# A decoder layer on eight cores: result columns as plain row halves, the rotation table loaded ahead of the constants, and new orders of issue

### Which function is being tuned?

```python
u = rmsnorm(h, g_mix[i])
proj = jnp.einsum('bsd,de->bse', u, w_in[i])
mq, mk, mv, dq, dk, dv, z = jnp.split(proj, offsets, axis=-1)
m_out = moba_attention(...)      # 8 heads of 64, causal, rotated q and k
d_out = diff_attention(...)      # 4 heads: softmax map minus lam times a second one
y = jnp.concatenate([m_out, d_out], axis=-1) * jax.nn.silu(z)
h = h + jnp.einsum('bse,ed->bsd', y, w_out[i])
pe = jnp.einsum('bsk,kd->bsd', p[i], w_ple[i])
gate = jax.nn.sigmoid(jnp.einsum('bsd,de->bse', rmsnorm(h, g_ple[i]), w_ple_gate[i]))
h = h + gate * pe
return rmsnorm(h, g_final)       # 512 tokens x 1024 columns, float32
```

### What does the change do?

The column block (n, b) now begins at column 512 b + 256 n. So partition half b holds 512 columns in a row of the result, and loads and stores of `xown`, `gfin` and `out` are one plain block for each partition half. Each of the two stores now needs both free halves. The columns of the output, gate and embedding weights are put in that order on the host, and `turned_gain` and the gate's waits follow it. The load of the rotation table goes ahead of that of the constants. The lists of TensorE, ScalarE and VectorE are reordered, and USES with them.

```diff
+            for t in range(ST):
+                sp.dma_start(rope_r[...], rope[:, 0:ROPE_DIM, t * P:(t + 1) * P]).then_inc(rope_in, 16)
             sp.dma_start(misc[:, :], w_all[NT, :, HEAD_COLS:HEAD_COLS + MISC_COLS]).then_inc(misc_in, 16)
             load_tile(4)
-            for t in range(ST):
-                sp.dma_start(rope_r[...], rope[:, 0:ROPE_DIM, t * P:(t + 1) * P]).then_inc(rope_in, 16)
...
-            for n in range(2):
-                sp.dma_start(xown[:, n, :], x_own[:, n * COLS:(n + 1) * COLS].rearrange("q (b c) -> b q c", b=2)).then_inc(xown_in, 16)
+            for b in range(2):
+                sp.dma_start(xown[b * OWN:(b + 1) * OWN, :, :], x_own[:, b * COLS:(b + 1) * COLS]).then_inc(xown_in, 16)
...
-                gains = g_final.rearrange("(n b c) -> n b c", n=2, b=2)[:, b, :]
+                gains = g_final[b * COLS:(b + 1) * COLS]
...
+            sp.wait_ge(f_out0, 1)
             sp.wait_ge(f_out1, 1)
-            sp.dma_start(out[:, COLS:].rearrange("q (b c) -> b q c", b=2), hg[:, 1, :]).then_inc(stored, 16)
+            sp.dma_start(out[:, COLS:], hg[OWN:P, :, :]).then_inc(stored, 16)
...
                 act.wait_ge(f_out0, 1)
-                act.dma_start(out[:, 0:COLS].rearrange("q (b c) -> b q c", b=2), hg[:, 0, :]).then_inc(stored, 16)
+                act.wait_ge(f_out1, 1)
+                act.dma_start(out[:, 0:COLS], hg[0:OWN, :, :]).then_inc(stored, 16)
...
-                pe_eng.wait_ge(ht_done, c // 2 + 1)
+                pe_eng.wait_ge(ht_done, c % 2 + 1)
...
             gate(0, 0)
             gate(1, 0)
-            gate(1, 1)
             turn_h(1)
+            gate(1, 2)
+            gate(0, 2)
             gate(0, 1)
-            gate(0, 2)
             gate(0, 3)
             gate(2, 0)
-            gate(1, 2)
+            gate(1, 1)
             gate(1, 3)
+            gate(2, 2)
             gate(2, 1)
-            gate(2, 2)
             gate(2, 3)
...
             gate_add(1)
+            gain_lower()
             f_add(0)
             f_add(1)
             gate_mul(2)
             gate_add(2)
             last_squares()
-            gain_lower()
             scale_upper()
...
-        return pair(w[:, n * COLS:(n + 1) * COLS], c)
+        return pair(w.reshape(-1, 2, 2, QW)[:, :, n, :].reshape(-1, COLS), c)
```

More of the change, by code:

```diff
@@ L34 @@
               "gate10 gate01 gate11 gate02 gate03 gate12 gate13")
-USES = tiles("k00 k01 k02 q00 q01 q02 q03 k03 z00 k10 z01 z02 z03 k11 q10 k12 q11 q12 q13 k13 z10 z11 z12 z13 v00 x00 "
-             "v01 v02 x01 x02 x03 v03 v10 v11 v12 out00 v13 ple00 ple10 out01 out10 out11 out02 out03 out12 out13 gate10 "
+USES = tiles("k00 k01 k02 q00 q01 q02 q03 k03 z00 k10 z01 z02 z03 k11 k12 q10 q11 q12 q13 k13 z10 z11 z12 z13 x00 x01 "
+             "x02 v00 x03 v01 v02 v03 v10 v11 v12 v13 ple00 ple10 out10 out00 out01 out02 out03 out11 out12 out13 gate10 "
              "gate00 gate11 gate01 gate02 gate03 gate12 gate13")
@@ L300, in _ @@
             load_x(8)
-            sp.dma_start(misc[:, :], w_all[NT, :, HEAD_COLS:HEAD_COLS + MISC_COLS]).then_inc(misc_in, 16)
-            load_tile(4)
             for t in range(ST):
@@ L305, in _ @@
                              rope[:, 0:ROPE_DIM, t * P:(t + 1) * P]).then_inc(rope_in, 16)
+            sp.dma_start(misc[:, :], w_all[NT, :, HEAD_COLS:HEAD_COLS + MISC_COLS]).then_inc(misc_in, 16)
+            load_tile(4)
             for j in range(5, 8):
@@ L608, in gate @@
                     last = two_halves(o, turned_h[:, kt, :], j, k, cols, kt == 0, kt == KT - 1)
-                if kt == KT - 1:
+                if c == ST - 1:
                     last.then_inc(gate_done, 1)
@@ L636, in _ @@
             keys(1, 0)
+            keys(1, 1)
+            own_chunk(1, 1)
+            own_turn(0)
             turn_keys(0)
-            own_turn(0)
-            keys(1, 1)
+            keys(1, 2)
+            score(0)
             turn_keys(1)
-            score(0)
-            own_chunk(1, 1)
             own_chunk(1, 2)
+            own_chunk(1, 3)
+            keys(1, 3)
             turn_keys(2)
-            own_chunk(1, 3)
-            keys(1, 2)
-            keys(1, 3)
             score(1)
             keys(1, 4)
-            own_chunk(2, 0)
             keys(1, 5)
             score(2)
+            own_chunk(2, 0)
+            own_chunk(2, 1)
+            turn_keys(3)
             turn_pair(0)
-            turn_keys(3)
-            own_chunk(2, 1)
+            keys(1, 6)
+            score(3)
             own_chunk(2, 2)
             own_chunk(2, 3)
-            score(3)
-            keys(1, 6)
             keys(1, 7)
-            turn_pair(1)
             own_chunk(3, 0)
             own_chunk(3, 1)
+            turn_pair(1)
             own_chunk(3, 2)
+            turn_keys(4)
             own_chunk(3, 3)
             weigh_tokens(0, 0)
+            own_turn(2)
+            turn_keys(5)
             weigh_tokens(0, 1)
-            own_turn(2)
             weigh_tokens(0, 2)
@@ L672, in _ @@
             weigh_tokens(1, 1)
-            turn_keys(4)
+            turn_keys(6)
             weigh_tokens(1, 2)
+            score(4)
+            own_turn(3)
             weigh_tokens(1, 3)
-            own_turn(3)
             weigh_tokens(2, 0)
-            turn_keys(5)
-            project_heads(0)
-            score(4)
             weigh_tokens(2, 1)
@@ L684, in _ @@
             weigh_tokens(3, 0)
-            project_heads(1)
-            turn_keys(6)
-            project_heads(2)
+            score(5)
             weigh_tokens(3, 1)
             weigh_tokens(3, 2)
+            project_heads(0)
             weigh_tokens(3, 3)
-            score(5)
+            turn_keys(7)
+            project_heads(1)
             values(0)
             score(6)
+            project_heads(2)
+            project_heads(3)
             turn_probs(4)
-            project_heads(3)
             values(1)
-            turn_keys(7)
             values(2)
+            turn_diff()
             turn_probs(5)
-            score(7)
             values(3)
@@ L703, in _ @@
             values(5)
-            turn_diff()
+            score(7)
             values(6)
+            values(7)
+            embed()
+            turn_probs(6)
+            mix_out(1, 0)
             mix_out(0, 0)
-            values(7)
-            turn_probs(6)
-            embed()
+            mix_out(0, 1)
+            turn_probs(7)
             weigh_values(4)
-            mix_out(0, 1)
             weigh_values(5)
-            turn_probs(7)
-            mix_out(1, 0)
-            mix_out(1, 1)
             weigh_values(6)
@@ L719, in _ @@
             mix_out(0, 3)
+            mix_out(1, 1)
             mix_out(1, 2)
@@ L915, in _ @@
             x_hi(2)
+            token_square(0)
             second_hi(0)
             x_hi(3)
-            token_square(0)
+            second_hi(1)
             x_hi(4)
+            x_hi(5)
             token_square(1)
             token_square(2)
-            second_hi(1)
             weights_hi(2)
-            x_hi(5)
             x_hi(6)
+            weights_hi(3)
             x_hi(7)
-            weights_hi(3)
             x_hi(8)
@@ L935, in _ @@
             table_copy()
+            own_copy(0)
             weights_hi(8)
-            own_copy(0)
             k_evict(0, 0)
@@ L941, in _ @@
             k_evict(0, 3)
+            weights_hi(11)
             q_round(0)
@@ L944, in _ @@
             k_round(1)
-            weights_hi(11)
             exponentials(0)
             weights_hi(13)
-            own_copy(1)
             weights_hi(15)
+            lambda_exps()
+            exponentials(1)
             weights_hi(23)
             weights_hi(24)
+            k_round(2)
+            own_copy(1)
+            z_gate(0)
+            scale_second(0)
             weights_hi(25)
[L953 to L957, removed]
             k_round(3)
             weights_hi(26)
+            maps_round(0)
             exponentials(2)
             exponentials(3)
-            maps_round(0)
             own_copy(2)
@@ L969, in _ @@
             maps_round(1)
+            k_round(4)
+            k_round(5)
             own_copy(3)
             q_round(1)
+            z_gate(1)
+            exponentials(4)
             weights_hi(32)
-            k_round(4)
-            k_round(5)
+            normalise(4)
+            k_round(6)
             weights_hi(33)
-            exponentials(4)
             weights_hi(35)
-            z_gate(1)
-            k_round(6)
-            normalise(4)
             exponentials(5)
-            exponentials(6)
+            k_round(7)
             heads_square()
             probs_copy(4)
+            weights_hi(37)
             normalise(5)
-            k_round(7)
+            exponentials(6)
+            exponentials(7)
             normalise(6)
[L988 to L991, removed]
             normalise(7)
@@ L995, in _ @@
             v_copy(2)
+            diff_copy()
             v_copy(3)
```

(72 more changed lines are left out.)

### Where does the old version spend its time?

How to read it: one execution, slowest core, us unless ns; L and a number is a source line. 1 busy time by engine, 2 the same in 40 slices (tenths; PEclk the granted TensorE clock), 3 DMA queues, 4 the chain that set the end, 5 groups by cost and what they waited for, 6 DMA issues and landing times.

```text
span 171.5 us, 2394 instructions; the slowest of 8 cores (151.1 to 171.5 us)
## 1 busy us (share of the span) xinstructions
PE 158.3 (92%) x934; PEld 122.9 (72%) x934; DVE 64.9 (38%) x140; ACT 62.4 (36%) x116; POOL 11.3 (7%) x25
## 2 busy tenths in 40 slices
PE   7999999999999999999999999999999999999100
PEld 6788688677857868687799988788887777568100
DVE  0546894314387291146431464332500001232600
ACT  3365950470378150557053342344004511112300
POOL 2000000763000000000000000010000000001100
PEclk9998888888888888888888888888888888888855
DMA  6799999999981699999990358833023000000001
GB/s 158 146 346 307 296 322 357 331 349 318 331 270 64 157 307 299 334 318 377 312 316 17 122 204 272 262 122 122 15 107 122 0 4 0 0 4 0 0 24 37
DMA packets 10873, 31.93 MB, mean 186 GB/s; under 512 B 1392, under 2 KB 2672, under 8 KB 10864
## 3 DMA queue, kind: packets, MB, share of 16 engines
q1 hardware_dynamic: 10014, 29.30, 53.3%
q0 software_dynamic: 576, 2.10, 3.6%
q10 hardware_dynamic: 274, 0.40, 0.6%
HBM read 31.53 MB, written 0.26 MB: 185 GB/s over the span
## 4 chain that ended last, share of the span: by engine, by line
PE 78%; DMA 7%; issue 4%; SPq 2%; DVE 1%; ACT 1%; POOLq 0%; POOL 0%
PE ow L474 10%; DMA landing<-in_w_all 7%; PE vb L387 6%; PE kb L388 5%; PE vb L388 5%; PE kb L391 5%; PE kb L387 5%; PE vb L391 5%; PE kb L474 3%; PE ow L443 3%; PE sc L474 3%; PE ou L461 3%; PE sc L516 1%; SPq L285 1%; PE vb L425 1%
## 5 line engine op out<-in xcount | busy, mean ns | idle before, releaser
L474 PE MATMUL ow<-landing,uown 128*64 128x256 f32 (+1 forms) x128 | 16.4, 408 | 0.0
L387 PE MATMUL vb<-store,usplit 128*128 128x512 f32 x32 | 14.7, 461 | 0.0
L1115 DVE CUSTOM_DVE_ANT_0 sc<-sc,mask 128x512 f32<-128x512 f32 x8 | 5.6, 700 | 22.1 <-PE sc L518 22.1
L388 PE MATMUL vb<-store,usplit 128*128 128x512 f32 x32 | 13.9, 433 | 0.0
L388 PE MATMUL kb<-store,usplit 128*128 128x512 f32 x32 | 13.9, 433 | 0.0
L391 PE MATMUL kb<-store,usplit 128*128 128x512 f32 x32 | 13.9, 433 | 0.0
L387 PE MATMUL kb<-store,usplit 128*128 128x512 f32 x32 | 13.9, 433 | 0.0
L391 PE MATMUL vb<-store,usplit 128*128 128x512 f32 x32 | 13.8, 433 | 0.0
L1019 DVE TENSOR_TENSOR store<-landing,store 128x1024 fp32r<-128x1024 f32 x10 | 12.1, 1220 | 3.9 <-ACT store L753 3.8
L474 PEld LDWEIGHTS ow<-landing,uown 128*64 128x64 f32 x128 | 9.4, 155 | 5.6 <-issue 1.8
L753 ACT ACTIVATE store<-landing 128x1024 fp32r<-128x1024 f32 x10 | 10.5, 1054 | 4.1 <-DMA landing<-in_w_all 2.4
(11 more groups left out here) (220 smaller groups left out, 305.5 us busy)
## 6 DMA issues: line engine op xcount, KB each, us to landing
landing<-in_w_all SPq DMA_DIRECT2D x48, 512.0 KB, 10.9
arena<-in_x_t SPq DMA_DIRECT2D x7, 256.0 KB, 11.0
landing<-in_w_all SPq DMA_DIRECT2D x3, 256.0 KB, 7.5
landing<-in_w_all ACTq DMA_DIRECT2D x1, 264.0 KB, 3.5
arena<-in_x_t SPq DMA_DIRECT2D x2, 128.0 KB, 3.3
mask<-in_mask_in SPq DMA_DIRECT2D x1, 256.0 KB, 11.3
xown<-in_x_own SPq DMA_DIRECT2D x2, 128.0 KB
gfin<-in_g_final SPq DMA_DIRECT2D x2, 128.0 KB, 4.7
```

Of the source, the lines that this page charges most:

```text
L387: mm(banks[t][:, :], u_h, w_h, start=kt == 0, stop=False)
L388: mm(banks[t][:, :], u_h, w_l, start=False, stop=False)
L474: last = mm(o[b * OWN:(b + 1) * OWN, 0:cols.stop - cols.start], left, w[:, cols], start=first, stop=end)
L1115: V_.tensor_tensor_reduce(sc[:, :], sc[:, :], mask[:, :], -1.0, 3e38, ALU.add, ALU.min, nmax[:, u:u + 1]).then_inc(maxes, 1)
```

### How fast was the old version?

| what | value |
|---|---|
| time, median of 3 runs | 173.15 us |
| profiled execution, time | 173.03 us |
| its span on the slowest core (5) | 171.5 us |
| spans of the cores | 171.1, 170.8, 151.1, 151.1, 170.9, 171.5, 171.2, 170.8 us |
| their granted TensorE clock | 0.815, 0.815, 0.976, 0.978, 0.812, 0.812, 0.813, 0.812 |
| TensorE (PE) busy on core 5 | 158.3 us, 92% |
| all that the waits view shows for PE on core 5 | 1.0 us, ahead of the first matmul |
| last matmul on core 5 ends (timeline) | 159.37 us |
| VectorE, ScalarE, GpSimd busy | 64.9, 62.4, 11.3 us |
| what the DMA engines move from 30 to 40 us | 338 GB/s |
| SyncE's last wait, for the landing of the stores (waits view) | 7.5 us |

### What was expected?

The prediction took TensorE to bound the kernel, with the gain in the tail behind its last matmul. 173.15 - 5.2 (stores) - 0.2 (last power) + 0.1 (waiting for both scalings) gave about 167.8 us, range 166.9 to 169.3.

### What happened to the run time?

New time over old: 0.9712, so faster.

The time fell from 173.05 us (median of 10 runs, 172.95 to 173.35) to 167.91 us (median of 10 runs, 167.57 to 168.42), measured together. The ratio is 0.9712, with a 95% interval of 0.9692 to 0.9731: 5.1 us less. The forecast was 167.8 us, with a range of 166.9 to 169.3.

The account below looks back on a forecast made before the run.

Parts of the forecast that it names:

- TensorE bounds the kernel: Whole kernel: TensorE is busy for 158.3 of 171.5 us and waits for nothing after its first 1.0 us.
- the new lists take nothing away: Reordered engine lists: there are no TensorE waits to take away, and the same matmuls stay.
- The stores land 4.8 to 5.8 us earlier: Tail behind the last matmul: stores using 16 DMA engines in place of two save 4.8 to 5.8 us, taken as 5.2.
- Waiting for both scalings: Just ahead of the stores: each now waits for both scalings, which end together, costing under 0.1 us.
- The last power on GpSimd: Tail: without the final gain product at that time, the power takes 0.55 us in place of 0.79, saving 0.2.
- The new gate order leaves no gap: Gate matmuls on TensorE: over 1 us of matmuls stays behind the second turn, so no gap opens.
- the load of xown frees the queue earlier: Load of xown: it frees the DMA queue earlier, but nobody waits for it; no term in the sum.

### Why was the prediction right, and the one term that the time does not show?

**The main cause.** The two stores of the result were spread over two of the core's 16 DMA engines before, and over all of them after, because the outermost dimension of the transfer on the result's side was the pair of partition halves and is now the 64 rows. With nothing changed but the two stores, cut into four of 64 rows each, the kernel took 168.23 us beside 173.19 us, which is 5.0 of the change's 5.1 us. With the change in place and only the outermost dimension put back to two, it took 174.45 us; with four, 171.20 us. The DMA share while the stores moved was 0.11 to 0.14 with two, 0.21 to 0.27 with four, and 0.75 in the first microsecond after the change. A share is a mean over the engines, so by itself it could also be 16 engines with little to do each; but the trace also has every piece of a store with its start and duration. By these, two pieces were under way most of the time before and with the dimension put back to two, four with four, and 16 after the change. The data moved for 6.5 us before, 7.1 with two put back, 4.2 with four, and 1.1 after the change. The Trainium skill, on its page "DMA: Bandwidth & Descriptors", section "Why a DMA increments its semaphore by 16 and not by 1", says that a transfer is dealt to the largest number of engines up to 16 that divides the slowest dimension of both sides. By that, two, four and 64 give 2, 4 and 16 engines; the shares and the pieces under way agree.

**"TensorE bounds the kernel, and the new lists take nothing away."** Held. TensorE (PE) was busy for 158.3 us before and 158.9 after, with one wait of 1.0 us ahead of the first matmul both times. Over the cores that ran at a granted clock of 0.81 to 0.83, the median time at which SyncE issued its store was 162.15 us before (six cores) and 162.17 after (eight). So all that the change does ahead of the stores comes to nothing in sum. That the lists alone bring or cost nothing is shown only to within a few tenths of a microsecond. A shorter time was still to be had behind it, because the end of a span is the landing of the stores, and TensorE has no part in that.

**"The stores land 4.8 to 5.8 us earlier; take 5.2."** Held: from the issue of the stores to the end of the span it was 8.8 us and is 3.5, that is 5.3 less. The 5.8 came from the full rate of a busy stretch (0.8 us for 256 KB in place of 6.6), and the 4.8 from the 3.3 us that two loads of 128 KB took from issue to landing. Both stores landed sooner than those loads, 2.4 and 2.7 us after issue, and the data moved for 1.1 us where the full rate would have given 0.8. That 5.2 came so close to 5.3 is in part luck: it was a choice between two bounds 1 us apart. The forecast read the slow stores as moving at 32 to 48 GB/s; one microsecond had only 28, which changes nothing in the sum.

**"Waiting for both scalings costs under 0.1 us."** Held. Each store now needs the result of both scalings, on ScalarE and on VectorE. These start at the same moment, 162.46 us on the slowest core, and end within 0.03 us of each other; the stores go out at 163.03, which is 0.57 us behind their start against 0.52 before.

**"The last power on GpSimd gets 0.2 us shorter, because the final gain product on VectorE no longer runs beside it."** Held: it took 0.79 us before and 0.55 after, and 0.79 again in the kernel after with the gain product put back beside it. The Trainium skill, on its page "SBUF — State Buffer", section "SBUF: two separate sides", says that a VectorE operation with two inputs in SBUF and a GpSimd operation that reads SBUF contend for a shared port, and that the one that starts first keeps it to its end while the other is blocked. The trace agrees in the direction: with the product put back, it started 0.05 us ahead of the power and kept its 0.43 us, and the power got 0.24 us longer. It does not show a wait for the whole 0.38 us that the product still had to run; the measured number is the 0.24.

The saving shows behind TensorE: from the end of the last matmul to the issue of SyncE's store it was 3.35 us on the slowest core before and is 3.17 after, which is the 0.24 less the 0.06 that SyncE's store now goes out later behind the scalings. It can't be seen in the issue time of the stores, because the last matmul ended 0.2 us later at the median (158.80 us before over the six cores at the lower clock, 158.99 after over eight). On the slowest core it ended 0.5 us later than on the slowest core before (159.87 against 159.37). There the clock fell from 1.00 to 0.81 between 11 and 12 us, where it fell between 13 and 14 before, and the 17 warming matmuls took 7.04 us instead of 6.43; both lengthen TensorE's work. Together they would even give about 1 us (an estimate: 0.6 from the warming matmuls, and 2 us at 0.81 in place of 1.00), so part of it was made up elsewhere, and no run shows where. The two rows of the windows view, first before, then after:

```profile
12.00:13.00 1.00, 1.00 (x6) 0.81 (x5) 1.00 (x3) 0.93 (x2) 0.00 (x0) 1.00 1.12 391
```

```profile
12.00:13.00 1.00, 1.00 (x5) 0.85 (x4) 1.00 (x3) 0.73 (x1) 0.00 (x0) 0.81 0.92 332
```

The mean clock of the first 20 us was 0.92 on four of the eight cores of the kernel after, where the kernel before had 0.94 or 0.95 on the cores that ended last. It was 0.91 and 0.92 on such cores also with the old lists and only the stores changed, so the early fall doesn't need the new lists; what brings it was not tried, and stays open.

**"The new gate order leaves no gap; the load of xown frees the queue earlier and nobody waits for it."** Held. TensorE shows no wait between the gate's blocks. The DMA engines are busy throughout at 53 us (share 1.09) where it ran at 0.13, and the kernel with only the stores changed, which kept the slow load, had 5.0 us of gain all the same.

The forecast sum was 173.15 - 5.2 - 0.2 + 0.1, about 167.8 us, and 167.91 was measured. The term that the time does not show is the 0.2 us of the power: the stores were issued no earlier at the median, because TensorE ended about as much later. That the sum met the measured time within 0.1 us is luck to that extent.

### What carries over to other kernels?

A DMA share that stands at 0.13 for microseconds, with a transfer under way, was two engines of 16 at work here: look at the outermost dimension of both sides of the transfer, above all on the last stores, where nothing can hide them. Cutting such a store so that 64 rows are outermost brought 5.0 us here without touching the layout; the size of the pieces (1 or 2 KB) mattered little beside it. When one engine is busy from start to end, what still pays is what comes behind its last instruction.

### What did the runs show of the hardware?

- Two engines moved 256 KB of stores in pieces of 1 KB at up to 48 GB/s, and at less at first (28 to 38 GB/s in the first three microseconds). In pieces of 2 KB, from rows taken two apart, they reached 51 GB/s but began at 18, and SyncE waited 8.1 us against 7.5 on the slowest core.
- In the fast part of those stores a piece of 1 KB took 0.046 us and one of 2 KB 0.084, that is 22 and 24 GB/s for each engine. With 16 engines at work a piece of 2 KB took 0.14 us in the first microsecond, so 16 engines were about five times as fast as two in their fast part, and not eight times (an estimate from these durations).
- With the rows taken two and four apart, doubling the engines from two to four took the last wait from 8.1 to 5.1 us, not to a half. With 16 engines and neighbouring rows 2.1 us were left, although the data moved for only 1.1.
- One chip ran the kernel before in 162.12 us where the other runs of it took 173.05 and 173.19. The cores that ended last had a granted clock of 0.88 to 0.90 there and 0.81 in the others. The gain was 5.0 us there and 5.1 here. As those runs were not at one clock, the firmer sign that the gain doesn't hang on TensorE's clock is the chip with both kinds of cores: with only the stores changed, cores above 0.96 gained 4.9 us, and the kernel, which ends with the cores at 0.81, gained 5.0.
